# Where the decode scores, the block turns and the last modulation chunk stand in the order of a decoder layer

### Which function is being tuned?

```python
mod = (silu(c) @ w_ada + b_ada)[:, None, :]
sh_a, sc_a, g_a, sh_f, sc_f, g_f = jnp.split(mod, 6, axis=-1)
u = x * (1 + sc_a) + sh_a
gb, conv_in, qn, qr, lat, kr = project(u, ...)       # low-rank q, latent kv, rotary key
conv_out, conv_state = short_conv(conv_prefix, conv_in, gb, conv_w)
attn_out = attend(qn, qr, lat, kr)                   # prompt: causal; sample: over the cache
a = jnp.concatenate([conv_out, attn_out], -1) @ w_o
x = layer_norm(ALPHA * x + (1 + g_a) * a, ln1_g, ln1_b)
u = x * (1 + sc_f) + sh_f
f = (silu(u @ w_gate) * (u @ w_up)) @ w_down
x = layer_norm(ALPHA * x + (1 + g_f) * f, ln2_g, ln2_b)

# the sample's attention (decode)
q_lat = einsum('bqhd,rhd->bqhr', q_nope, w_uk)
s_past = (einsum('bqhr,bkr->bhqk', q_lat, lat_past) + einsum('bqhd,bkd->bhqk', q_rope, kr_past)) * SM
s_new  = (einsum('bqhr,bkr->bhqk', q_lat, latent)   + einsum('bqhd,bkd->bhqk', q_rope, k_rope)) * SM
p = softmax(concatenate([s_past, s_new], -1), -1)
o = einsum('bqhr,rhd->bqhd', p[..., :n] @ lat_past + p[..., n:] @ latent, w_uv)
```

### What was edited?

The sample's projection of the mixer half (`output_s(0, ...)`) leaves its place behind the prompt's projection and goes to PSUM banks 2 and 3, one half before and one behind score half 2; `output(1, 0)` and `output(1, 1)` stand on both sides of score half 1. The new token's score comes ahead of `output(0, 1)`. Modulation chunk 17 (`partial`, `columns`, `gate_rows`, with ScalarE's and VectorE's parts) moves from between the score halves to behind the last one and into the join. VectorE's turns 3, 4 and 5 stand ahead of the second half of the residual, of the statistics and of the norm's factors. The tiles of `gate_up` in the join are dealt out anew, so that they run two or three tiles behind where they were.

```diff
@@ -311,7 +311,7 @@
 ACC = ((3, 5), (4, 6))
-VALUE_BANK, S_NEW_BANK, WOS_CONV_BANKS = 3, 6, (4, 5)
+VALUE_BANK, S_NEW_BANK, WOS_CONV_BANKS = 3, 6, (2, 3)
 D_BANKS, J_BANK, P_BANKS = (4, 5, 6, 7), 0, (0, 4)
@@ -599,10 +599,10 @@
         normalise(0)
-        row_of_sums(17)
         normalise(1)
...
         modulate_x1(1)
+        row_of_sums(17)
@@ -983,13 +983,10 @@
         last.then_inc(valued, 1)
-        output(0, 1).then_inc(wo_sum, 1)
-        output_s(0, 0, WOS_CONV_BANKS[0])
-        output_s(0, 1, WOS_CONV_BANKS[1])
         for k in range(KV):
...
-
+        output(0, 1).then_inc(wo_sum, 1)
@@ -1020,27 +1017,27 @@
         pe.wait_ge(snew_out, 1)
-        pe.wait_ge(wos_out, 2)
         score_half(0)
         pe.wait_ge(mix_attn, 1)
-        for half in range(2):
-            output(1, half).then_inc(wo_sum, 1)
+        output(1, 0).then_inc(wo_sum, 1)
         score_half(1)
+        output(1, 1).then_inc(wo_sum, 1)
+        output_s(0, 0, WOS_CONV_BANKS[0])
         score_half(2)
+        output_s(0, 1, WOS_CONV_BANKS[1])
         pe.wait_ge(wo_read, 2)
...
         columns(16)
-        partial(17)
+        score_half(4)
         gate_rows(16)
-        score_half(4)
-        columns(17)
         score_half(5)
-        gate_rows(17)
         turn_x1(0)
...
         score_half(7)
+        partial(17)
+        pe.wait_ge(wos_out, 2)
@@ -1053,21 +1050,24 @@
-        gate_up(0, (0, 1, 2))
+        gate_up(0, (0,))
         pe.wait_ge(j_top, 1)
...
         pe.transpose(ps[0:1, J_BANK, 0:P], top_col[:, 0:1], ident[:]).then_inc(j_turned, 1)
-        gate_up(0, (3, 4))
+        columns(17)
+        gate_up(0, (1, 2))
         pe.wait_ge(j_rep, 1)
         pe.matmul(ps[:, J_BANK, 256:257], top_rep[:].rearrange("p i h -> p (i h)"), ones[0:1, 0:1], start=True, stop=True).then_inc(j_col, 1)
-        gate_up(0, (5, 6, 7))
+        gate_up(0, (3,))
+        gate_rows(17)
+        gate_up(0, (4, 5))
         pe.wait_ge(bc_out, 4)
...
             last.then_inc(p_d_turned, 1)
-        gate_up(1, (0, 1))
+        gate_up(0, (6, 7))
         pe.wait_ge(pT_d_ok, 2)
@@ -1076,7 +1076,7 @@
         last.then_inc(d_weighed, 1)
-        gate_up(1, (2,))
+        gate_up(1, (0,))
         pe.wait_ge(o_part_ok, 1)
@@ -1084,19 +1084,19 @@
         pe.matmul(ps[0:H, D_SUM, KVR:KVR + 1], p_new[:], lat_s[:, KVR:], start=False, stop=True).then_inc(j_sum, 1)
-        gate_up(1, (3, 4))
+        gate_up(1, (1, 2))
         pe.wait_ge(j_norm, 1)
...
         last.then_inc(j_oT, 1)
-        gate_up(1, (5,))
+        gate_up(1, (3,))
         pe.wait_ge(j_oT_out, 1)
...
         last.then_inc(j_val, 1)
-        gate_up(1, (6, 7))
+        gate_up(1, (4, 5))
         pe.wait_ge(mix_s_ok, 1)
@@ -1137,30 +1137,31 @@
-        gate_up(2, (0, 1))
+        gate_up(1, (6, 7))
         pe.wait_ge(wos_out, 4)
...
         last.then_inc(wos_turned, 1)
-        gate_up(2, (2,))
+        gate_up(2, (0,))
         sample_mean(0, 6)
-        gate_up(2, (3, 4))
+        gate_up(2, (1, 2))
         sample_variance(0, 6)
-        gate_up(2, (5, 6, 7))
+        gate_up(2, (3, 4, 5))
         turn_h(0)
-        gate_up(3, (0,))
+        gate_up(2, (6,))
         pe.wait_ge(u2s_ok, 2)
...
             last.then_inc(wos_sum, 1)
-        gate_up(3, (1, 2, 3))
+        gate_up(2, (7,))
+        gate_up(3, (0, 1))
         pe.wait_ge(wos_out, 4 + GU_ON_PE)
...
         last.then_inc(wos_turned, 1)
-        gate_up(3, (4, 5, 6, 7))
+        gate_up(3, (2, 3, 4, 5, 6, 7))
         turn_h(1)
@@ -1504,21 +1505,19 @@
         gated_output(0)
+        residual(0)
+        turn_half(3)
         gated_output(1)
-        residual(0)
         residual(1)
-        turn_half(3)
+        turn_half(4)
         statistics(0)
...
         modulation(16)
-        turn_half(4)
+        turn_half(5)
         norm_factors()
         gate(16)
-        modulation(17)
-        turn_half(5)
         turn_half(6)
-        gate(17)
         turn_half(7)
@@ -1529,8 +1528,10 @@
         ts(top_rep[:, :, 0:H], top_row[:].unsqueeze(1).to_broadcast([1, 4, H]), -1.0, None, ALU.mult).then_inc(j_rep, 1)
+        modulation(17)
         dve.wait_ge(j_col, 1)
         copy(top_col[:, 1:2], ps[:, J_BANK, 256:257]).then_inc(j_col_out, 1)
+        gate(17)
         dve.wait_ge(p_d_ok, 2)
@@ -1577,10 +1578,10 @@
         hidden(0)
-        hidden(1)
         for half in range(2):
...
             tt(wo_part[:, half], ps[:, WO_BANKS[half], :], wo_conv[half], ALU.add).then_inc(wos_out, 1)
+        hidden(1)
         sum_s(x_s[:], 2 * KD, 6, wos_turned)
...
```

### What did one profiled run look like?

One profiled execution on the slowest core, in us unless ns is written; L12 is line 12 of the kernel. 1 busy time (PEld: TensorE's weight loads), 2 busy tenths in 40 slices (PEclk: granted clock), 3 DMA queues, 4 the chain that ended last, 5 costly groups with the idle time before them and its releaser, 6 DMA issues.

```text
span 378.4 us, 5815 instructions; the slowest of 8 cores (371.0 to 378.4 us)
## 1 busy us (share of the span) xinstructions
PE 354.4 (94%) x2400; PEld 207.3 (55%) x2400; DVE 202.8 (54%) x426; ACT 75.9 (20%) x179; POOL 32.3 (9%) x47
## 2 busy tenths in 40 slices
PE   5699999999999998999999799999999999999991
PEld 4367655869846454555454355454544444466671
DVE  1012208767823246348455650035888998099955
ACT  1122232623032142210104045012111011210000
POOL 1000002006000006421100000240000000000000
PEclk9599999999999898999999899998999999999998
DMA  6999999999999999647587400372799999957001
GB/s 156 309 317 328 329 318 314 316 297 321 326 334 339 327 348 331 234 171 307 215 293 253 197 2 2 132 226 87 261 308 324 341 352 354 333 197 305 2 0 56
DMA packets 12447, 94.25 MB, mean 249 GB/s; under 512 B 2307, under 2 KB 3972, under 8 KB 7428
## 3 DMA queue, kind: packets, MB, share of 16 engines
q1 hardware_dynamic: 9648, 80.59, 62.6%
q0 software_dynamic: 1472, 11.54, 9.0%
q10 hardware_dynamic: 1300, 1.75, 1.6%
HBM read 93.18 MB, written 0.69 MB: 248 GB/s over the span
## 4 chain that ended last, share of the span: by engine, by line
PE 89%; DVE 4%; DMA 2%; ACT 2%; issue 1%; SPq 0%; DVEq 0%; ACTq 0%
PE ps L1052 21%; PE ps L1180 10%; PE ps L699 9%; PE ps L777 6%; PE ps L683 6%; PE ps L891 4%; PE ps L875 4%; PE ps L1003 4%; PE ps L960 4%; DMA arena_y<-in_w_kv 2%; PE ps L1076 2%; PE ps L695 2%; PE ps L759 1%; PE ps L866 1%; DVE arena_y L1453 1%
## 5 line engine op out<-in xcount | busy, mean ns | idle before, releaser
L1052 PE MATMUL ps<-ring,u_own 128*128 128x512 f32 x176 | 82.2, 611 | 0.0
L1052 PEld LDWEIGHTS ps<-ring,u_own 128*128 128x128 f32 x176 | 32.2, 193 | 36.4 <-issue 36.3
L1267 DVE SCALAR_TENSOR_TENSOR arena_y<-ring,u_s,arena_y 128x512 f32<-128x512 f32 x63 | 47.4, 752 | 2.2
L1180 PE MATMUL ps<-ring,arena_y 128*128 128x256 f32 (+1 forms) x132 | 38.7, 452 | 0.0
L699 PE MATMUL ps<-arena_y,arena_x 128*128 128x288 f32 x128 | 37.3, 436 | 1.3 <-ACT arena_x L480 1.3
L1229 DVE TENSOR_REDUCE mod_tmp<-ps 128x8 f32<-128x32 f32 (+1 forms) x18 | 3.3, 181 | 58.6 <-PE ps L695 58.6
L1180 PEld LDWEIGHTS ps<-ring,arena_y 128*128 128x128 f32 x132 | 24.8, 191 | 11.3 <-issue 9.1
L699 PEld LDWEIGHTS ps<-arena_y,arena_x 128*128 128x128 f32 x128 | 24.0, 201 | 10.6 <-issue 2.7
L683 PE MATMUL ps<-ring,cT 128*32 128x512 f32 (+1 forms) x288 | 25.9, 483 | 3.7 <-DMA arena_y<-in_w_kv 3.7
L1267 DVE SCALAR_TENSOR_TENSOR arena_x<-ring,h_s,arena_x 128x1024 f32<-128x1024 f32 x21 | 27.0, 1285 | 1.1
L777 PE MATMUL ps<-u_own,ring 128*128 128x145 f32 (+1 forms) x192 | 23.9, 284 | 0.0
(11 more groups left out here) (336 smaller groups left out, 409.0 us busy)
## 6 DMA issues: line engine op xcount, KB each, us to landing
ring<-in_w_gu SPq DMA_DIRECT2D x11, 2048.0 KB, 14.7
ring<-in_w_ada SPq DMA_DIRECT2D x10, 2048.0 KB, 23.3
ring<-in_w_dn SPq DMA_DIRECT2D x5, 2048.0 KB, 11.6
ring<-in_w_conv SPq DMA_DIRECT2D x3, 2048.0 KB, 21.6
ring<-in_w_early SPq DMA_DIRECT2D x8, 512.0 KB, 11.7
arena_x<-in_x_cols SPq DMA_DIRECT2D x8, 512.0 KB, 12.3
ring<-in_w_wo SPq DMA_DIRECT2D x2, 2048.0 KB, 13.3
ring<-in_w_cq SPq DMA_DIRECT2D x1, 1536.0 KB, 32.0
```

Source lines behind the costliest of these rows:

```text
L1052: last = pe.matmul(ps[:, GU_BANKS[n % 2], :], u2T[:, k], w_gu[n][:, k], start=k == 0, stop=k == KD - 1)
L1180: return pe.matmul(ps[:, bank, 0:cols.stop - cols.start], hT[:, j], w_dn[j // 4][:, j % 4, cols], start=j == 0, stop=j == KF - 1)
L1267: last = ts(acc, w, s, None, ALU.mult) if first and j == 0 else stt(acc, w, s, acc, ALU.mult, ALU.add)
```

### How long did it take before?

| | before |
|---|---|
| median of 3 runs | 382.31 us (380.5 to 382.98) |
| the profiled execution | 380.25 us |
| its span, slowest core (core 6) | 378.4 us |
| spans of the 8 cores | 371.0 to 378.4 us |
| granted TensorE clock, mean of a core | 0.964 to 0.981 |
| TensorE products busy | 354.4 us, 94% of the span |
| VectorE busy | 202.8 us, 54% |

### What happened to the run time?

New time over old: 0.9892, so faster.

| | before | after |
|---|---|---|
| median of 20 runs | 382.7 us | 378.5 us |
| ratio of the comparable runs | | 0.9892, 95% interval 0.9865 to 0.9919 |
| the profiled execution, and its slowest core | 380.25 and 378.4 us | 376.81 and 375.0 us |
| spans of the 8 cores | 371.0 to 378.4 us | 365.8 to 375.0 us |

The change made the kernel 1.1% faster, about 4.1 us. Some executions of every kernel here have one die at a lower clock and are 4% and more longer; they are left out of all ratios, and where too few others are left, no ratio is given.

A forecast was written before the change was run, and what follows sets the result against it. The prediction took TensorE's chain, from the prompt's output projection to the gate and up products, as the bound. Removed waits of 0.87 + 2.71 + 1.48 = 5.06 us, kept at 4.5, gave 377.8 us, range 375.0 to 381.8.

The forecast's parts named there:

- halves that stand too close and to buffers freed late: Sample's score halves: each needs a 2.32 us VectorE turn that starts only when an earlier half frees its buffer; turns fall behind.
- 1.85 us of product put elsewhere and for cover: Modulation chunk of 1.85 us goes behind the last half; chunk 17's columns and gate rows sit between covering gate/up tiles.
- The sum, 0.87 + 2.71 + 1.48 = 5.06 us, kept at 4.5: TensorE's copy gap, turn wait and lowered clock removed; 4.5 us kept since one or two turns will be tight.
- The 2.71: Ahead of score half 5: TensorE's 2.71 us wait for its VectorE turn, claimed to go.
- The 1.48 of lowered clock: Half 5 ran 3.44 us against 1.96 elsewhere; the extra 1.48 us read as lowered clock after the gap.
- The 0.87 us gap: Ahead of half 0: TensorE stood still 0.87 us for ScalarE's copy of the sample's projection, claimed to go.
- The 0.5 us set aside for tight turns: Score halves: 5.06 us cut to 4.5, since one or two VectorE turns will be tight.
- the turn of half 6, foreseen as just level: In the new order every turn is ready when TensorE comes to it, that of half 6 just level.
- Behind the join the gain should reach the end.: Behind the join TensorE runs without gaps, so the gain, 4.5 us kept, should reach the end.
- The feared late chunk: First gate and up chunk lands near 212, first use near 215; if held, TensorE waits 7 us, kernel takes 385 us.

### Why was the prediction right, and where its steps missed?

The forecast was 377.8 us, 1.2% under before; measured were 378.5 us and a ratio of 0.9892. Direction and main term held. That the size came so near is in part luck: one term was counted twice too large, another was missing, and the chain around the change gained 2.48 us on the mean core of the profiled executions, not 4.5. Over the comparable runs the mean core gained 3.2 us.

In what follows "the stretch" is the time from TensorE's first output product to its first gate and up product, on the mean of eight cores of one profiled execution: 48.46 us before and 44.32 us after, with 1.66 us of chunk 17 moved behind it. An "issue wait" is an idle time of TensorE for which the profile shows nothing it waited for.

**Main cause.** TensorE waited 2.71 us on every core ahead of score half 5 for VectorE's block turn; the change took this wait away on every core. VectorE could have turned that block earlier, but in its list the turn stood behind a modulation step that itself waited for TensorE's transposes. The chain of waits of the kernel before, core 6:

```profile
200.34 1.96 PE ps L1003 x64
...
208.41 0.60 PE ps L695 x4
...
209.04 0.20 DVE mod_tmp L1229
...
209.35 2.32 DVE arena_y L1453
```

The first row is half 3, whose end at 202.3 us frees the buffer of half 5; the turn started 7 us later, right behind the modulation step. Exchanging these two steps alone in the old kernel brought 379.8 us beside 382.2 (ratio 0.9941, interval 0.9896 to 0.9985), about half of the gain, and the wait was gone or down to 0.17 and 0.75 us. In its trace the stretch was only 0.73 us shorter, since issue waits grew from 0.80 to 2.92 us. The prediction named this wait and its length, but put it down to halves that stand too close and to buffers freed late; the trace and the exchange show that the place in VectorE's list was enough to cause it.

**Chunk 17.** The prediction took its move for 1.85 us of product put elsewhere and for cover. The runs show another role. With the chunk back between the halves and all else as in the change, no turn wait returned, but the time was 380.6 us (0.9949 of the kernel before), and TensorE stood still for 3.74 us on the mean core in issue waits: the early use frees a slot of the weight ring, and a third 2 MB load then runs through the score halves. Holding the two later loads back in that same kernel took the waits to 0 and the stretch from 48.19 to 43.62 us. So a good part of what the move brings is that it delays a load. The move alone, in the old order, left 1.83 us of turn waits, and the time from the first output to the first down product at 155.83 us, beside 155.88. In the traces neither part alone shortens that time (156.57 us for the spacing without the move), while both together bring it to 153.45.

**The sum, 0.87 + 2.71 + 1.48 = 5.06 us, kept at 4.5.** The 2.71 is right. The 1.48 of lowered clock was read on the slowest core and counted in full; the half behind the wait ran at 3.38 to 3.47 us on four cores and at 1.96 on the other four, so the term is 0.74 us on the mean core. Core 4 of the kernel before, TensorE's timeline:

```profile
209.63 1.96 PE L1003 MATMUL ps<-arena_y,q_rep 32*32 32x256 f32 x64 [2.71 <-DVE arena_y L1453]
```

The same wait, and no lowered clock behind it: the granted clock was 1.00 on core 4 from 209.6 to 211.6 us, and 0.56 on core 6 while its half 5 ran, from 211.7 to 215.2 us. The 0.87 us gap is worth 0.58: it partly hid small products of the new token's score, which take 0.17 + 0.12 us of their own in the chain after. Dealing the work out finely costs a little, which the sum left out: two score halves side by side ran in 3.88 us, apart in 1.89 + 0.43 + 1.89 = 4.21 us. So far that makes 0.58 + 2.71 + 0.74 - 0.33 = 3.70 us, against 2.48 measured.

The term that was missing for the rest is the issue wait: 0.80 us on the mean core before and 1.13 after, up to 1.76. Such a wait costs more than its recorded length: with one load held back in the changed kernel the waits fell by 1.09 us and the stretch by 2.03. How the rest divides further is not shown. The 0.5 us set aside for tight turns was not needed: no turn is waited for, on any core, and the turn of half 6, foreseen as just level, ended 0.05 us ahead of its half.

**"Behind the join the gain should reach the end."** On the mean core it did: from the first gate to the first down product it took 1.71 us more, with 1.66 us of work moved in, and from there to the end 47.94 us in both. On the slowest core of the profiled execution it did not. In the join it waited 1.16 us for a VectorE step (z_s) and then ran 6.8 us at the lower clock, where before it had waited 0.25 us and run so for 3.4; that part took 112.5 us instead of 108.6. Such waits of 0.16 to 1.35 us stand on some cores of every kernel measured here, with the old join and the new, so they are not put down to the change.

**The feared late chunk.** The forecast's way to a slower kernel put the first gate and up chunk at 212 us against a first use near 215. On core 6 it was sent for at 194.9 us and landed at 205.6, and the first gate product at 214.6 us waited for no load. The late slot probably did cost something, through instructions and not through weights: with the sample's projection put back early, so that the chunk is sent for 13.5 us sooner, issue waits fell from 1.13 to 0.19 us on the mean core, and the stretch was 0.75 us shorter although the wait for ScalarE's copy was back; the ratio, 0.9873 (0.9808 to 0.9939), does not tell the two kernels apart.

**Left open.** That the issue waits are waits for instruction packets held up inside the DMA engines was not seen directly, since the trace has no time for their request. Shown is that the waits come and go with the bulk loads, and that each ended 2.2 to 3.6 us after a 16 KB packet of the instruction queue had started.

### What carries over to other kernels?

When TensorE idles on "issue" in a run of many short products, look at what the DMA engines carry just then: move a bulk load that has slack out of that stretch before touching the products. Here one more semaphore condition on one load took the changed kernel from a ratio of 0.9892 (0.9865 to 0.9919) to 0.9784 (0.9724 to 0.9844) of the kernel before, each measured beside its own runs of that kernel. Hold no more than has slack: with two loads held, the second came up to 1.82 us late on four cores. For an in-order engine, look at what stands ahead of a late step in its own list before spreading the consumers; and read a term that hangs on the clock on all cores, not on the slowest alone.

### What the hardware did that I had not expected

Instructions seem to compete with data. The instruction queue's 16 KB packets themselves take 0.9 to 2.6 us, but under back-to-back 2 MB loads at 303 to 319 GB/s two of them came 13.3 us apart where score halves use one in 3.5 to 4 us, and TensorE stood still for 2.1 and 2.7 us; with two of the loads held, the gaps through the score halves were 7.3 us at most on that core, and there was no such wait. The Trainium skill, "Runtime: NRT & Kernel Launch", section "Instruction fetch mechanics", says that each engine's instructions are refilled in blocks of 16 KiB, 256 instructions, over a DMA queue of its own; the trace agrees, with 19 packets of 16 KB beside TensorE's 4,800 recorded products and weight loads. The same section of the Trainium skill calls the cost of a block boundary mostly hidden; if these waits are rightly read as waits for blocks, here it was not, with 3.74 us on the mean core in the worst kernel, and the measurement decides.

The same idle time need not lower the clock. After the same 2.71 us of idling, in one execution, cores 2, 3, 6 and 7 had the lower clock (1.2 of 2.4 GHz) for 3.4 us and ran the next 64 products in 3.38 to 3.47 us; cores 0, 1, 4 and 5 kept the full clock and ran them in 1.96 us. The four that kept it had stood still in issue waits for 0.85 to 2.04 us since the first output product, the others for 0 to 0.77 us. Why the clock fell on the one and not on the other is open.
